# New order of the first w_in tiles and of the pooling, and a last w_down sweep in 384 and 128 columns

**Profiler page.** The page is one execution under the profiler, slowest core; times in us unless marked ns, Lnnn a source line. Parts: engine busy times, 40 slices in busy tenths (PEclk is TensorE's granted clock), DMA queues, the critical chain, the costliest instruction groups (busy, mean ns, idle before and its releaser), DMA issues.

```text
span 3134.5 us, 39198 instructions; the slowest of 8 cores (3127.3 to 3134.5 us)
## 1 busy us (share of the span) xinstructions
PE 3054.4 (97%) x14580; PEld 1405.4 (45%) x14580; DVE 1626.9 (52%) x2132; ACT 688.5 (22%) x1178; POOL 140.2 (4%) x269
## 2 busy tenths in 40 slices
PE   6999989999999999999999999999999999999996
PEld 2444434444444444444444444444444444444445
DVE  6599999755101332212769799977530122112238
ACT  3222221234211111001121222231431100100132
POOL 0000000010000000000000000001000000000000
PEclk9999999999999999999999999999999999999998
DMA  7799934498544654444784443256964444443434
GB/s 165 114 131 135 136 83 167 153 211 218 109 81 73 139 111 72 80 78 95 168 220 85 81 76 73 95 183 202 247 121 71 78 80 71 79 80 70 80 81 162
DMA packets 87465, 372.47 MB, mean 119 GB/s; under 512 B 7536, under 2 KB 11888, under 8 KB 55024
## 3 DMA queue, kind: packets, MB, share of 16 engines
q0 software_dynamic: 36624, 277.37, 45.8%
q1 hardware_dynamic: 50656, 92.60, 9.6%
HBM read 546.62 MB, written 50.33 MB: 190 GB/s over the span
## 4 chain that ended last, share of the span: by engine, by line
PE 81%; issue 11%; DVE 6%; DMA 2%; ACT 1%; DVEq 0%; SPq 0%; ACTq 0%; POOLq 0%
PE pb L284 79%; DVE cc L968 2%; DMA f<-x 1%; PE pb L313 1%; DVE pt L814 1%; PE pb L298 1%; DVE f L923 0%; DMA slot<-w_in 0%; PE pb L307 0%; DVE acq L814 0%; DVE acs L814 0%; DVE acq L818 0%; DVE f L814 0%; DVE cc L1030 0%; DVE e L818 0%
## 5 line engine op out<-in xcount | busy, mean ns | idle before, releaser
L284 PE MATMUL pb<-u,slot 128*128 128x512 bf16 x8512 | 1848.6, 380 | 5.5 <-DVE u L814 3.3
L284 PEld LDWEIGHTS pb<-u,slot 128*128 128x128 bf16 x8512 | 833.2, 98 | 1017.9 <-issue 23.0
L284 PE MATMUL pb<-hid,slot 128*128 128x512 bf16 (+1 forms) x4352 | 889.1, 367 | 1.8 <-DVE accH L814 1.8
L284 PEld LDWEIGHTS pb<-hid,slot 128*128 128x128 bf16 x4352 | 426.9, 98 | 463.6 <-issue 3.7
L1091 DVE TENSOR_TENSOR hid<-rs 128x512 bf16<-128x512 f32 x256 | 176.7, 691 | 822.4 <-ACT rs L725 822.2
L968 DVE SCALAR_TENSOR_TENSOR cc<-aa,cst,cc 128x1024 f32<-128x1024 bf16 (+1 forms) x600 | 593.2, 1063 | 0.2 <-ACT cc L629 0.2
L725 ACT ACTIVATE rs<-pb 128x512 f32<-128x512 f32 x256 | 152.6, 597 | 994.0 <-PE pb L284 974.2
L814 DVE TENSOR_TENSOR f<-pb,f 128x512 f32<-128x512 f32 (+1 forms) x208 | 134.8, 649 | 400.7 <-PE pb L284 400.1
L814 DVE TENSOR_TENSOR accY<-pb,accY 128x512 f32<-128x512 f32 x105 | 71.9, 685 | 87.2 <-ACT pb L703 86.6
L284 PE MATMUL pb<-pA,slot 128*128 128x512 bf16 x512 | 114.7, 379 | 0.0
L284 PE MATMUL pb<-pB,slot 128*128 128x512 bf16 x512 | 114.4, 379 | 0.0
(11 more groups left out here) (128 smaller groups left out, 1224.1 us busy)
## 6 DMA issues: line engine op xcount, KB each, us to landing
slot<-w_half POOLq DMA_DIRECT2D x64, 1024.0 KB, 6.2
slot<-w_up POOLq DMA_DIRECT2D x64, 1024.0 KB, 8.3
slot<-w_dn POOLq DMA_DIRECT2D x64, 1024.0 KB, 8.3
slot<-w_in POOLq DMA_DIRECT2D x56, 1024.0 KB, 11.7
h_keep<-f SPq DMA_DIRECT2D x4, 4096.0 KB, 16.0
out<-f SPq DMA_DIRECT2D x12, 1024.0 KB, 5.9
w_half<-w_o POOLq DMA_DIRECT2D x8, 1024.0 KB, 42.2
cc<-x SPq DMA_DIRECT2D x32, 256.0 KB, 9.2
```

The lines of the kernel that those rows point to most:

```text
L284: inst = e.matmul(bk[:, 0:cols_n], lhsT=w[:, k * n + c0:k * n + c0 + 128], rhs=rhs(k), start=(k == 0), stop=(k == nk - 1))
```

**Starting point.**

| what | value |
|---|---|
| time, median of 3 runs | 3136.71 us |
| the profiled execution | 3136.07 us, its span 3134.5 us |
| TensorE busy over the span | 3054.4 us (97%) |
| VectorE busy over the span | 1626.9 us (52%) |
| TensorE busy in 0 to 20, 20 to 40, 40 to 60 us | 4.64, 12.86, 17.02 us |
| TensorE busy in 60 to 80, 80 to 100, 100 to 120 us | 17.82, 18.50, 17.98 us |
| TensorE matmuls in 1940 to 1960, 1960 to 1980 us | 94, 45 |
| granted clock in the same two windows | 1.00, 0.83 |
| mean of one 128x512 matmul in 1940 to 1960 us | 0.213 us (20.00 / 94) |
| first GLU product on VectorE | starts at 133.6 us |

**Computes.**

```python
u = rms_norm(h, g_pre_mix)
z, v, g, gate_a, gate_b = split(u @ w_in)        # 1024, 1024, 1024, 2048, 2048
y_a = (causal_pool(z, windows 2/4/8/16) - z, mapped per group, scaled) @ w_pool_out
a = v * sigmoid(g)
c = causal_depthwise_conv(a, 31 taps) + b_dw
y_b = silu(layer_norm(c)) @ w_conv_out
m = sigmoid(gate_a) * y_a + sigmoid(gate_b) * y_b
h = h + rms_norm(m @ w_o, g_post_mix)
f = square(relu(rms_norm(h, g_pre_mlp) @ w_up)) @ w_down      # 2048 -> 8192 -> 2048
out = h + rms_norm(f, g_post_mlp)
```

**Change tried.** Pass 0 multiplies all six first tiles with half 0, then all six with half 1. Only v0 uses unnormalized x in half 0; v0, g0 and z0 use it in half 1. The unnormalized x has a buffer of its own (`raw`, in the place of `aa`), written by ScalarE for half 0 (after its squares) and by VectorE for half 1. Tiles gb1 and gb2 go to ring slots 6 and 7. The sigmoid of g0 comes before the evictions of z1, gb1, gb2 in half 1. The weight queue waits for x's fifth piece before its first tile and for no other piece; half 1 of x waits for the fifth weight tile. In both passes pooling of j = 4 to 7 comes before `glu(4)` and `glu(5)`, and the LayerNorm sums of half 0 stand at gate tile 15, group 2 (before: tile 16, group 0 in pass 0; tile 15, group 3 in pass 1). The last sweep takes half 1 in 384 and 128 columns.

```diff
+    raw = sb(A0, [128, 16, 512], BF16, "raw")
...
-    SUMS_AT = {0: (16, 0), 1: (15, 3)}
-    SQUARES_AT = {0: {(3, 3): (0, 1), (8, 3): (2, 3), (13, 0): (4, 5), (15, 3): (6, 7)},
-                  1: {(3, 3): (0, 1), (8, 3): (2, 3), (12, 3): (4, 5), (15, 1): (6, 7)}}
-    ROOT_AT = {0: (16, 1), 1: (16, 0)}
+    SUMS_AT, ROOT_AT = (15, 2), (15, 3)
+    SQUARES_AT = {(3, 3): (0, 1), (8, 3): (2, 3), (12, 0): (4, 5), (15, 0): (6, 7)}
...
+        ring = itertools.cycle(range(4))
         for i, (name, src) in enumerate(ahead):
-            add_tile(name, src, i % 4)
+            add_tile(name, src, i + 2 if s == 0 and i in (4, 5) else next(ring))
...
-        return [(0, 0, 512), (1, 0, 256), (1, 256, 256)]
+        return [(0, 0, 512), (1, 0, 384), (1, 384, 128)]
...
                 if s == 0:
-                    held = []
+                    early = {}
+                    e.wait_ge(dve_done, T.at("dve", "a0", 0, 15))
+                    ones_sum(("N1", 0, 0), accY, "act")
+                    for kind, t in RAW + NEXT:
+                        early[kind, t] = arrive((kind, 0, t))
+                        if kind == "v":
+                            raw_tile(kind, 0, early[kind, t])
+                        else:
+                            in_tile(kind, 0, t, early[kind, t], (0,))
                     for kind, t in RAW:
-                        w = arrive((kind, 0, t))
-                        held.append(w)
-                        raw_tile(kind, 0, w)
+                        raw_tile(kind, 1, early[kind, t])
...
             for k in range(16):
                 e.wait_ge(x0_in[k // 2], 16)
                 x_square(0, k)
+            for k in range(4):
+                raw_u(k)
+            root(("N1", 0, 0), i_r[0])
+            for k in range(4, 16):
+                raw_u(k)
...
-            for k in range(16):
-                raw_u(0, k)
-                if k >= 2:
-                    x_sum(0, k - 1)
-            x_sum(0, 15)
+            for k in range(1, 16):
+                x_sum(0, k)
+            inverse(i_r[0], "N1", 0, 0)
+            for k in range(12):
+                scaled(0, k)
+            raw_evict("v", 0)
...
+            for k in range(16):
+                raw_u(k)
+                if k >= 2:
+                    x_sum(1, k - 1)
+            x_sum(1, 15)
+            inverse(i_r[1], "N1", 0, 1)
...
                 taps((0, 1), 16, KCONV)
+                for j in range(4, 8):
+                    pool(j)
                 glu(4)
                 glu(5)
-                for j in range(4, 8):
-                    pool(j)
                 taps((2, 3), 1, 10)
...
-                ahead = 4 if s == 0 else 14
+                ahead = 12
                 half_taps(1, LATE, 0, ahead)
                 ln_stats(0)
...
-                if i == 1:
-                    e.wait_ge(x0_in[2], 16)
-                if i == 2:
-                    e.wait_ge(x0_in[7], 16)
-                if i == 3:
-                    e.wait_ge(x1_in[1], 16)
+                if i == 0:
+                    e.wait_ge(x0_in[4], 16)
...
-            e.wait_ge(tile_in[1], 16)
+            e.wait_ge(tile_in[6], 16)
```

More of the change, by code:

```diff
@@ L1 @@
 import contextlib
+import itertools
 import numpy as np
@@ L292, in raw_tile @@
                 for k in range(16):
-                    if kind == "v" and (h == 0 or k < 8):
+                    if kind == "v" and h == 1:
                         e.wait_ge(dve_done, T.at("dve", "ux", h, k))
@@ L297, in raw_tile @@
                     for oc in range(2):
-                        inst = e.matmul(bks[oc], lhsT=w[:, k * 256 + oc * 128:k * 256 + oc * 128 + 128], rhs=U[:, h, k, :],
+                        inst = e.matmul(bks[oc], lhsT=w[:, k * 256 + oc * 128:k * 256 + oc * 128 + 128], rhs=raw[:, k, :],
                                         start=(k == 0), stop=(k == 15))
@@ L332, in in_tile_pairs @@
                         group((kind, s, 2 * t + oc, h), "act", w, 256, oc * 128, 16, lambda k: U[:, h, k, :], u_pace(s, h))
-                        if (n_gate, 2 * oc + h) == SUMS_AT[s]:
+                        if (n_gate, 2 * oc + h) == SUMS_AT:
                             ln_sums(s, 0)
@@ L344, in tensor @@
                     for kind, t in RAW:
-                        w = arrive((kind, 0, t))
-                        held.append(w)
-                        raw_tile(kind, 0, w)
+                        raw_tile(kind, 1, early[kind, t])
                         if kind == "v":
-                            e.wait_ge(dve_done, T.at("dve", "a0", 0, 15))
-                            ones_sum(("N1", 0, 0), accY, "act")
+                            e.wait_ge(dve_done, T.at("dve", "a0", 1, 15))
+                            ones_sum(("N1", 0, 1), accH, "act")
@@ L351, in tensor @@
                             e.wait_ge(dve_done, T.at("dve", "mss"))
                             ones_sum(("NM",), mss, "act", 7, 16)
-                    for (kind, t), w in zip(RAW, held):
-                        raw_tile(kind, 1, w)
                     e.wait_ge(dve_done, T.at("dve", "uTm"))
-                    for (kind, t), w in zip(RAW, held):
+                    for kind, t in RAW:
                         for oc in range(2):
-                            meta_group(kind, oc, w, oc * 128, oc)
+                            meta_group(kind, oc, early[kind, t], oc * 128, oc)
@@ L359, in tensor @@
                         leave((kind, 0, t))
-                    three = []
                     for kind, t in NEXT:
[L362 to L369, removed]
+                        in_tile(kind, 0, t, early[kind, t], (1,))
@@ L370, in tensor @@
                         if kind == "z":
                             for oc in range(2):
-                                meta_group("z", 2 + oc, w, oc * 128, oc)
+                                meta_group("z", 2 + oc, early[kind, t], oc * 128, oc)
                         leave((kind, 0, t))
@@ L531, in scalar, with raw_u @@
             e.wait_ge(cst_in, 16)
+            def raw_u(k):
+                e.activation(out=raw[:, k, :], in_=F[:, 0, k, :], func=AF.Copy, scale=gpm[:, k:k + 1]).then_inc(
+                    act_done, T.up("act", "ux", 0, k))
             for k in range(16):
@@ L641, in group_evict, with raw_copy, x_squares @@
                                     act_done, T.up("act", "grp", s, j, h))
-                if s == 0:
+                def raw_copy(kind, held):
+                    for j in range(2):
+                        e.wait_ge(mm_done, T.at("mm", kind, 0, j, 1))
+                        e.activation(out=held[:, j, 512:1024], in_=bank_of(kind, 0, j, 1), func=AF.Copy).then_inc(
+                            act_done, T.up("act", kind, 0, j, 1))
+                def x_squares(g):
+                    e.wait_ge(x1_in[g], 16)
+                    for k in range(4 * g, 4 * g + 4):
+                        x_square(1, k)
+                if s == 0:
+                    for kind, t in RAW[1:] + NEXT:
+                        if (kind, t) == NEXT[1]:
+                            x_squares(0)
+                        if (kind, t) == NEXT[2]:
+                            x_squares(1)
+                            x_squares(2)
+                        for oc in range(2):
+                            in_evict(kind, 0, 2 * t + oc, 0)
+                    x_squares(3)
+                    raw_copy("v", vst)
+                    root(("N1", 0, 1), i_r[1])
+                    root(("NM",), mrt, 16)
+                    raw_copy("g", sgst)
+                    for j in range(2):
+                        e.wait_ge(dve_done, T.at("dve", "g", 0, j, 1))
+                        e.activation(out=sgst[:, j, 512:1024], in_=sgst[:, j, 512:1024], func=AF.Sigmoid).then_inc(
+                            act_done, T.up("act", "gs", 0, j))
                     for kind, t in RAW:
@@ L646, in scalar @@
                             meta_evict(kind, j)
-                    for h in range(2):
-                        for kind, t in NEXT:
+                    for kind, t in NEXT:
+                        for oc in range(2):
+                            in_evict(kind, 0, 2 * t + oc, 1)
+                        if kind == "z":
                             for oc in range(2):
[L650 to L661, removed]
+                                meta_evict("z", 2 + oc)
+                            first_tap(0)
+                            first_tap(1)
                 n_gate = 2 if s == 0 else 0
@@ L671, in scalar @@
                                 at = (n_gate, 2 * oc + h)
-                                for j in SQUARES_AT[s].get(at, ()):
+                                for j in SQUARES_AT.get(at, ()):
                                     conv_square(s, 0, j)
-                                if at == ROOT_AT[s]:
+                                if at == ROOT_AT:
                                     ln_root(s, 0)
@@ L825, in vector, with raw_u @@
```

(29 more changed lines are left out.)

**After the run.** The kernel now needs 0.85% less time.

The changed kernel takes 0.9915 of the time before (95% interval 0.9895 to 0.9934), so it is faster by about 0.85%. The profiled executions took 3136.07 us before and 3108.55 us after: 27.5 us less.

What follows compares the result with a forecast made beforehand. TensorE was taken as 97% busy, so only its gaps could move: the start, the two waits for sums, and the end. Gains of 22 + 7 + 1 = 30 us gave 3107 us, range 3086 to 3130 us.

Steps and rivals of the forecast that it cites:

- The two sums: LayerNorm sums of both passes: early sigmoid and moved pooling remove VectorE's waits, gain about 22 us if a few us stay.
- pass 1's wait of 7.4 us: TensorE's wait for pass 1's LayerNorm sums: with clock recovery, 45 matmuls where 94 fit, a loss of about 10 us.
- pass 0's of 11.2: TensorE's wait for pass 0's LayerNorm sums: by the same proportion as pass 1, a loss of about 14 us.
- That sums were asked for earlier: Sums asked for 2 groups (6.9 us) or 1 group (3.4 us) earlier, covered by VectorE's removed waits of 20.7 and 18.3 us.
- The start: Up to 120 us, some 31 us of TensorE gaps: six tiles give work while half 1 arrives; net gain about 7 us.
- 10 us later as forecast: At the start, TensorE's first matmul waits for all of x's half 0, about 10 us later than before.
- The end: End of the kernel, set by VectorE: the 384 and 128 columns gain 1 us.
- finish the last sweep 5 us later: Last sweep: four pairs of about 1.76 us enter a 128-column sweep, so VectorE finishes it some 5 us later.
- the last four pairs and the inverse give back 6: After the last sweep: the last four pairs and the inverse, at half the size, give back about 6 us.
- The way to the other side: Slower, about 3145 us, if late weight tiles and half 1 stop TensorE 25 us more and VectorE is late to the sums.

**Why the prediction was right.**

**Main cause.** VectorE stopped standing idle before its GLU products, so the LayerNorm sums were ready when TensorE asked. TensorE's 18.6 us of waiting for them went, and the two stages around the sums are 12.1 and 9.7 us shorter, 21.8 us together, of 27.5 us that the whole execution gained. Both reorderings are needed. With the pooling put back behind the GLU products the kernel took 3132.88 us in place of 3108.55, TensorE waited 11.9 and 11.0 us for the sums, and the two stages were 13.8 and 14.0 us longer. With g0's sigmoid put back behind the evictions it took 3125.53 us. No run moved the sums' place alone.

**The two sums, forecast at 22 us.** Right, at 21.8. The step that carried it was to price a wait by the matmuls missing from its window, and not by the wait alone: pass 1's wait of 7.4 us was priced at about 10 and returned 9.7; pass 0's of 11.2 at about 14 and returned 12.1. (The proportion that the forecast names gives 15, 10 x 11.2 / 7.4, not 14.) In the window from 1960 to 1980 us of the kernel before, with its 7.5 us gap, the mean granted clock was 0.83, between the levels of 1.2 and 2.4 GHz, and it was 1.00 in the window ahead of the gap. That sums were asked for earlier cost next to nothing. In the changed kernel VectorE's last addition and TensorE's sum in pass 0 read so, from the timeline of each engine (idle time in brackets):

```profile
420.99 1.48 DVE L826 TENSOR_TENSOR acq<-acq,csq 128x512 f32<-128x512 f32 x2
```

```profile
422.73 1.10 PE L314 MATMUL pb<-acs,ones 128*128 128x512 f32 x2 [0.72 <-ACT gsa L576]
```

The addition ends at 422.47 us and TensorE, which had stood for 0.72 us, starts at 422.73: the sums are just in time in pass 0. In pass 1 VectorE is about 4 us ahead.

**The start, forecast at 7 us.** The direction was right, the term, for which the forecast gave no sum, too small: 10.6 us on core 3. There TensorE's first matmul with weights begins at 26.1 us (the sum of the squares at 22.3) in place of 15.9, 10 us later as forecast. But after that it hardly stops:

```profile
0.00:20.00 20.00, 0.00 (x0) 0.00 (x0) 9.17 (x18) 9.44 (x16) 4.04 (x11) 1.00 0.88 244
20.00:40.00 20.00, 13.94 (x48) 5.31 (x48) 16.29 (x22) 11.83 (x20) 0.00 (x0) 1.00 1.02 170
40.00:60.00 20.00, 19.62 (x91) 8.85 (x92) 1.10 (x2) 4.87 (x7) 0.00 (x0) 1.00 1.00 178
60.00:80.00 20.00, 19.49 (x90) 8.78 (x89) 15.63 (x31) 11.69 (x22) 0.00 (x0) 1.00 0.56 186
80.00:100.00 20.00, 19.08 (x169) 9.93 (x168) 16.73 (x24) 6.62 (x15) 2.09 (x4) 0.94 0.16 23
100.00:120.00 20.00, 20.00 (x121) 9.38 (x119) 16.20 (x22) 5.52 (x9) 1.05 (x2) 0.98 1.17 181
```

These are stretches of the changed kernel on core 3: the length, TensorE busy and its matmuls, weight loads, VectorE, ScalarE, GpSimd, the clock, and DMA. The same core before, TensorE alone:

```profile
20.00:40.00 20.00, 12.88 (x35) 0.77 0.86 201
40.00:60.00 20.00, 18.32 (x82) 0.97 1.00 242
60.00:80.00 20.00, 16.97 (x104) 1.00 0.02 5
80.00:100.00 20.00, 17.80 (x130) 0.91 0.88 134
100.00:120.00 20.00, 18.54 (x107) 0.91 0.30 56
```

The counts mix matmuls of 512 and of 16 columns. Up to 120 us core 3 of the changed kernel begins 380 of the bf16 matmuls of 512 columns, the kernel before 331. The 49 more are worth 10.4 us at 0.213 each. Only 3.6 us of that is less standing still (TensorE busy for 92.1 us against 88.6). The rest, about 7 us by estimate, is the clock: in the five windows of 20 us from 20 to 120 us it reads 1.00, 1.00, 1.00, 0.94 and 0.98, and before, on the same core, 0.77, 0.97, 1.00, 0.91 and 0.91. Busy time hides this, since at the lower clock it holds fewer matmuls. The forecast priced gaps and left the clock of this stage out. No run took the start apart further.

**The end, forecast at 1 us.** About 2 us. The forecast let VectorE finish the last sweep 5 us later and the last four pairs and the inverse give back 6. Both held, the first somewhat too large. From the last w_pool_out product of pass 1 to VectorE's last addition of squares core 3 took 966.1 us before (3116.8 - 2150.7), and core 5 970.0 after (3088.0 - 2118.0; core 5, since core 3 lost 2.8 us there to its clock, as told below): 3.9 us later, not 5. From that addition to the end it was 17.0 us before (3133.8 - 3116.8) and 11.0 after (3107.0 - 3096.0, and the same on core 5): 6.0 us back. In all 983.1 us became 981.0, 2.1 less. With the 384 and 128 columns alone in the kernel before, the time from the last w_pool_out product to the end fell from 983.1 to 981.3 us. The stage table shows 3.8 us only because its last boundary stands behind 32 matmuls that became wider.

**What the forecast didn't see.** Its terms came out at about 34.5 us on core 3 (21.8, 10.6 and 2.1), and 26.8 us arrived. Two things took the rest, both on core 3. First, the two extra slots shift the ring of four by two places for the rest of pass 0. So the second w_o tile of half 1 went into the slot that comes free last, and on four of the eight cores TensorE waited 2.5 to 2.7 us for it; on core 3 the wait and the lower clock behind it cost about 4.2 us. Second, core 3 ran twice for about 15 us at a granted clock of 0.81, without a gap of TensorE, which cost about 5.7 us. Against these 9.9 us stand 2.0 by which the stage from the first w_pool_out to the first w_down product would otherwise be shorter than before (337.8 us with the ring in step, 339.8 before). With the ring put back in step the kernel took 3100.50 us, 8.1 us less: the wait was on no core, and neither was the clock of 0.81. That the shifted ring brings the 0.81 isn't shown: with the ring shifted and the pooling or g0's sigmoid put back, no core had it. So the forecast of 3107 us hit 3108.55 partly by luck: the terms that were too small and the losses that it missed nearly cancel.

**The way to the other side** didn't happen: half 0 of the six tiles kept TensorE busy until half 1 of x was there, and after 41 us no wait of the start was longer than 0.9 us.

**What to carry to other kernels.**

When one engine's fixed list of work makes the others late, look for the idle time inside that list, however far ahead of the wait it lies, and move work with earlier inputs into it; here two such idle times, 20.7 and 18.3 us, were worth 21.8 us at the far end, and each fix alone left a wait in pass 0. A buffer that changes its place in a ring changes who frees the slot of every later tile until the ring is dealt anew: follow the slots to the end of the ring, not only where they are changed. Price a gap of TensorE by the matmuls missing around it, not by its length. When stages of two kernels are compared, see that the same work stands ahead of each boundary: here 32 wider matmuls made a gain of 2 us look like 3.8.

**What the runs showed of the hardware.**

Busy time of TensorE doesn't tell work. In the kernel before, from 20 to 40 us, a bf16 matmul took 0.32 us of busy time ((12.86 - 2.49) / 32, without the four float32 matmuls of the sums) at a mean clock of 0.74, against 0.213 us at 1.00. Not all of it is the clock: from 18.6 to 26.2 us, at 1.00, 16 matmuls that ran in pairs with waits between them took 4.74 us, 0.30 each. The Trainium skill ("TensorE: Matmul & The Clock Gate", section "Part 1: The HAM clock gate") says that the array runs at 1.2 GHz when it has been idle and at 2.4 GHz once it is busy; the trace agrees in direction, with 0.74 in a stretch with waits of up to 4.3 us and 1.00 in unbroken ones.

Not expected: in the changed kernel the granted clock also falls where TensorE shows no gap. On core 3 the stretch from 2220 to 2240 us reads 0.89, with 85 matmuls in place of 94:

```profile
2220.00:2240.00 20.00, 20.00 (x85) 0.89 1.05 365
```

The columns are length, TensorE busy and its matmuls, clock, DMA share and GB/s. Windows of 5 us show what the mean hides: the clock stands at 0.81, neither of the two levels, for about 15 us, and at 1.00 on both sides. All eight cores of this execution show such a stretch, of 4 to 15 us, cores 2 and 3 two of 15 us; no core of the other five kernels' profiled executions shows one. Transfers ran at 334 to 352 GB/s then, but that isn't the cause alone: with the ring of slots in step the same place ran at 1.00 with 355 and 360 GB/s (715 to 720 and 2225 to 2230 us on core 3). What causes it is open.
